# Sums of squares of the norms: ones-matmuls per block, or fp32 adds on GpSimd and one ones-matmul per norm

## The edit

For each RMS norm ScalarE squares the eight channel blocks in fp32, the first into an accumulator (the buffer that later holds the reciprocal root), the others into two rotating fp32 buffers. GpSimd adds them, the last add writes bf16, and one matmul with ones sums over the partitions. The norms of the mixer side and of the first FFN take the two buffers `ntmp` that `apply` also uses; the final norm has two of its own. LayerNorm's sum and sum of squares are added up likewise, in `meanb` and `varb`, and the VectorE copies to bf16 are gone. A PSUM bank is taken only when the sum is complete.

```diff
--- before.py
+++ after.py
@@ -285,7 +285,7 @@
         ACT = Eng("act", newsem("s_act"), True)
         DVE = Eng("dve", newsem("s_dve"), True)
         SP = Eng("sp", newsem("s_sp"), False)
-        PL = Eng("pool", newsem("s_pool"), False)
+        PL = Eng("pool", newsem("s_pool"), True)
 
         ones_bf = sb("ones", [128, 128], BF16)
         vecs = sb("vecs", [128, NV])
@@ -316,8 +316,9 @@
         ntmp = [sb(f"ntmp{k}", [128, T]) for k in range(2)]
         rstd_m = sb("rstdm", [128, T])
         rstd_o = sb("rstdo", [128, T])
-        xsq = [sb(f"xsq{k}", [128, T], BF16) for k in range(4)]
-        xsqo = [sb(f"xsqo{k}", [128, T], BF16) for k in range(2)]
+        sqb = sb("sqb", [128, T], BF16)
+        sqbo = sb("sqbo", [128, T], BF16)
+        sqo = [sb(f"sqo{k}", [128, T]) for k in range(2)]
         with ExitStack() as e1:
             sb1 = lambda name, shape, dt=F32: e1.enter_context(nc.sbuf_tensor("sb_" + name, shape, dt))
             hidB = sb1("hidB", [128, FC, T], BF16)
@@ -355,7 +356,7 @@
         r_hid = [RL(FC), RL(FC)]
         hids = [hidA, hidB]
         r_fs = RL(NFS); r_rs = RL(NRS); r_cs = RL(NCS)
-        r_sgf = RL(2); r_ntmp = RL(2); r_rm = Res(); r_ro = Res(); r_xsq = RL(4); r_xsqo = RL(2)
+        r_sgf = RL(2); r_ntmp = RL(2); r_rm = Res(); r_ro = Res(); r_sqb = Res(); r_sqbo = Res(); r_sqo = RL(2)
         r_ux = RL(4); r_gy = RL(4); r_xr = RL(2); r_xrb = RL(2); r_ab = RL(2); r_mb = RL(2); r_bt = RL(2)
         r_ub = RL(4); r_urep = Res(); r_cvb = Res(); r_cvsq = Res(); r_mean = Res(); r_var = Res(); r_sgm = Res()
         mixer_res = r_ux + r_gy + r_xr + r_xrb + r_ab + r_mb + r_bt + r_ub + [r_urep, r_cvb, r_cvsq, r_mean, r_var, r_sgm]
@@ -600,20 +601,36 @@
             return [act(dst[:], ps[:, bank, :], AF.Ln, [r_bank[bank]], [r_dst], bias=EPS, scale=scale, tset="E"),
                     act(dst[:], dst[:], AF.Exp, [r_dst], [r_dst], scale=-0.5, tset="E")]
 
-        def stats(xt, r_xt, sq, r_sq, name, bank, before=None):
-            n = len(sq)
-            pend = []
+        def add(out, a, b, reads, writes):
+            return Op(PL, lambda h: [h.tensor_tensor(out=out, in0=a, in1=b, op=ALU.add)], reads, writes, 1.15)
+
+        def accum(st, src, r_src):
+            sq, r_sq, name, acc, r_acc, accb, r_accb, k = st
+            st[7] = k + 1
+            if k == 0:
+                yield act(acc[:], src, AF.Square, [r_src], [r_acc])
+                return
+            q = nxt(name, 2)
+            yield act(sq[q][:], src, AF.Square, [r_src], [r_sq[q]])
+            if k < 7:
+                yield add(acc[:], acc[:], sq[q][:], [r_sq[q]], [r_acc])
+            else:
+                yield add(accb[:], acc[:], sq[q][:], [r_sq[q], r_acc], [r_accb])
+
+        def stat_m():
+            return [ntmp, r_ntmp, "ntmp", rstd_m, r_rm, sqb, r_sqb, 0]
+
+        def stat_o():
+            return [sqo, r_sqo, "sqo", rstd_o, r_ro, sqbo, r_sqbo, 0]
+
+        def total(st, bank):
+            return mm(bank, [(ones_bf[:], st[5][:])], [st[6], r_ones])
+
+        def stats(xt, r_xt, st, before=None):
             for fc in range(8):
                 if before is not None:
                     yield before(fc)
-                q = nxt(name, n)
-                yield act(sq[q][:], xt[:, fc, :], AF.Square, [r_xt[fc]], [r_sq[q]])
-                pend.append((q, fc))
-                if len(pend) == n:
-                    f0 = pend[0][1]
-                    yield mm(bank, [(ones_bf[:], sq[q0][:]) for q0, _ in pend], [r_sq[q0] for q0, _ in pend] + [r_ones],
-                             first=(f0 == 0), last=(fc == 7))
-                    pend = []
+                yield from accum(st, xt[:, fc, :], r_xt[fc])
 
         def apply(xt, r_xt, hi, gs, sh, r_gsv, r_shv):
             pend = []
@@ -651,9 +668,11 @@
                     got = yield lambda: hpool.take(1)
                     hslot[t] = got[0]
                     yield lambda: normlock.take(1)
+                    st = stat_m()
+                    yield from stats(xs[si], r_x[si], st)
                     got = yield lambda: bankM.take(1)
                     bank = got[0]
-                    yield from stats(xs[si], r_x[si], xsq, r_xsq, "xsq", bank)
+                    yield total(st, bank)
                     yield rstd_ops(rstd_m, r_rm, bank, 1.0 / D)
                     bankM.give(bank)
                     if t == 0:
@@ -948,13 +967,24 @@
                           bias=vecs[:, V_CONVB + c:V_CONVB + c + 1], scale=0.5, cost=0.7)
                 bankM.give(b)
                 yield copy(ub[:, c, 0:30], ub[:, c, T:T + 30], [], [r_ub[c]], 0.17)
+            cx = [ux[:, c, 3:3 + T] for c in range(4)]
+            yield act(varb[:], cx[0], AF.Square, [r_ux[0]], [r_var])
+            for c in range(1, 4):
+                if c == 1:
+                    yield add(meanb[:], cx[0], cx[1], [r_ux[0], r_ux[1]], [r_mean])
+                elif c == 2:
+                    yield add(meanb[:], meanb[:], cx[2], [r_ux[2]], [r_mean])
+                else:
+                    yield add(cvb[:], meanb[:], cx[3], [r_ux[3], r_mean], [r_cvb])
+                yield act(sgm[:], cx[c], AF.Square, [r_ux[c]], [r_sgm])
+                if c < 3:
+                    yield add(varb[:], varb[:], sgm[:], [r_sgm], [r_var])
+                else:
+                    yield add(cvsq[:], varb[:], sgm[:], [r_sgm, r_var], [r_cvsq])
             got = yield lambda: bankM.take(2)
             bs, bq = got
-            for c in range(4):
-                yield copy(cvb[:], ux[:, c, 3:3 + T], [r_ux[c]], [r_cvb])
-                yield act(cvsq[:], ux[:, c, 3:3 + T], AF.Square, [r_ux[c]], [r_cvsq])
-                yield mm(bs, [(ones_bf[:], cvb[:])], [r_cvb, r_ones], first=(c == 0), last=(c == 3))
-                yield mm(bq, [(ones_bf[:], cvsq[:])], [r_cvsq, r_ones], first=(c == 0), last=(c == 3))
+            yield mm(bs, [(ones_bf[:], cvb[:])], [r_cvb, r_ones])
+            yield mm(bq, [(ones_bf[:], cvsq[:])], [r_cvsq, r_ones])
             yield act(meanb[:], ps[:, bs, :], AF.Copy, [r_bank[bs]], [r_mean], scale=1.0 / 512, cost=0.6)
             yield act(varb[:], ps[:, bs, :], AF.Square, [r_bank[bs]], [r_var], scale=1.0 / 512, cost=0.6)
             yield stt(varb[:], ps[:, bq, :], 1.0 / 512, varb[:], ALU.mult, ALU.subtract, [r_bank[bq]], [r_var], 0.69)
@@ -996,9 +1026,11 @@
                 got = yield lambda: hpool.take(1)
                 hi = got[0]
                 yield lambda: normlock.take(1)
+                st = stat_m()
+                yield from stats(xt, r_xt, st)
                 got = yield lambda: bankM.take(1)
                 bank = got[0]
-                yield from stats(xt, r_xt, xsq, r_xsq, "xsq", bank)
+                yield total(st, bank)
                 yield rstd_ops(rstd_m, r_rm, bank, 1.0 / D)
                 bankM.give(bank)
                 yield from apply(xt, r_xt, hi, gs2, sh2, [r_gs2, r_gs2], [r_sh2, r_sh2])
@@ -1008,9 +1040,7 @@
                 yield lambda: ("R", i) in flags and ("C", i) in flags
                 k0 = NCT * i + 6
                 yield lambda: normlock.take(1)
-                got = yield lambda: bankM.take(1)
-                sbank = got[0]
-                pend = []
+                st = stat_m()
                 oev = []
 
                 def oevict(items):
@@ -1018,9 +1048,7 @@
                         yield stt(xt[:, oc, :], ps[:, b, :], gt2[:, oc:oc + 1], xt[:, oc, :], ALU.mult, ALU.add,
                                   [r_bank[b], r_gt2], [r_xt[oc]])
                         bankM.give(b)
-                        q = nxt("xsq", 4)
-                        yield act(xsq[q][:], xt[:, oc, :], AF.Square, [r_xt[oc]], [r_xsq[q]])
-                        pend.append((q, oc))
+                        yield from accum(st, xt[:, oc, :], r_xt[oc])
                 for oc in range(8):
                     k = k0 + oc // 2
                     yield cring.has(k)
@@ -1030,14 +1058,12 @@
                     yield proj(b, sl, r_sl, oc % 2, hi)
                     if oc % 2 == 1:
                         cring.done(k)
-                    for (q, o) in pend:
-                        yield mm(sbank, [(ones_bf[:], xsq[q][:])], [r_xsq[q], r_ones], first=(o == 0), last=False)
-                    pend = []
                     yield from oevict(oev)
                     oev = [(b, oc)]
                 yield from oevict(oev)
-                for (q, o) in pend:
-                    yield mm(sbank, [(ones_bf[:], xsq[q][:])], [r_xsq[q], r_ones], first=False, last=(o == 7))
+                got = yield lambda: bankM.take(1)
+                sbank = got[0]
+                yield total(st, sbank)
                 hpool.give(hi)
                 yield rstd_ops(rstd_m, r_rm, sbank, 1.0 / D)
                 bankM.give(sbank)
@@ -1055,9 +1081,11 @@
                     yield flag(("x3c", t, 0))
                 si = xslot2[t]
                 xt, r_xt = xs[si], r_x[si]
+                st = stat_o()
```

(3 more changed lines are left out.)

## The program it belongs to

```python
def rmsnorm(x, g):
    return x * lax.rsqrt(jnp.mean(x * x, axis=-1, keepdims=True) + 1e-6) * g

def layernorm(x, g, b):
    mu = jnp.mean(x, axis=-1, keepdims=True)
    var = jnp.mean(jnp.square(x - mu), axis=-1, keepdims=True)
    return (x - mu) * lax.rsqrt(var + 1e-6) * g + b

mod = silu(c) @ w_mod + b_mod                      # sh, sc, gt of each sub-layer
h = ada_rmsnorm(x, g_ffn1, sh1, sc1)
x = x + 0.5 * gt1 * swiglu_ffn(h, w_ffn1_in, w_ffn1_out)     # hidden width 2816

h = ada_rmsnorm(x, g_mix, sh2, sc2)
u_val, u_gate, u_x, u_y = split(h @ w_in, 4)                 # 512 channels each
y_conv = silu(layernorm(conv31(u_val * sigmoid(u_gate)), ln_g, ln_b))
y_rnn  = gelu(u_y) * rg_lru(conv4(u_x))
x = x + gt2 * (concatenate([y_conv, y_rnn]) @ w_out)

h = ada_rmsnorm(x, g_ffn2, sh3, sc3)
x = x + 0.5 * gt3 * swiglu_ffn(h, w_ffn2_in, w_ffn2_out)
return ada_rmsnorm(x, g_final, f_shift, f_scale)
```

## Baseline

| | before |
|---|---|
| time, median of 3 | 2527.22 us (2520.13 to 2544.75) |
| time of the profiled execution | 2541.48 us |
| its span (slowest core) | 2539.9 us |
| spans of the 8 cores | 2509.7 to 2539.9 us |
| TensorE busy | 2361.8 us (93%), 11392 matmuls |
| VectorE, ScalarE busy | 966.7 us, 970.3 us (38% each) |
| GpSimd busy | 89.4 us (4%), 174 instructions |
| granted TensorE clock, mean of each core | 0.969 to 0.981 |

### Profiler output for the unedited kernel

The page is one execution under the profiler, slowest core; times in us unless marked ns, Lnnn a source line. Parts: engine busy times, 40 slices in busy tenths (PEclk is TensorE's granted clock), DMA queues, the critical chain, the costliest instruction groups (busy, mean ns, idle before and its releaser), DMA issues.

```text
span 2539.9 us, 33851 instructions; the slowest of 8 cores (2509.7 to 2539.9 us)
## 1 busy us (share of the span) xinstructions
PE 2361.8 (93%) x11392; PEld 1046.1 (41%) x11392; DVE 966.7 (38%) x1565; ACT 970.3 (38%) x1469; POOL 89.4 (4%) x174
## 2 busy tenths in 40 slices
PE   0999899998999599999999999999999999999996
PEld 0444344443444243434444444434444444444442
DVE  4321224333433135335335345345345354354121
ACT  3210322201310254454444546556447455464222
POOL 0000000000000000000000000000000000000000
PEclk9999888999999799999999999999999999999998
DMA  8787698779876767854654655554556446444452
GB/s 251 174 185 159 167 255 173 174 164 265 225 182 188 235 160 182 224 168 141 228 167 140 213 164 178 183 162 154 200 176 207 153 151 205 150 152 157 147 185 91
DMA packets 126632, 459.62 MB, mean 181 GB/s; under 512 B 16912, under 2 KB 33680, under 8 KB 122640
## 3 DMA queue, kind: packets, MB, share of 16 engines
q1 hardware_dynamic: 111344, 348.14, 43.3%
q0 software_dynamic: 15120, 109.32, 20.0%
HBM read 431.05 MB, written 75.50 MB: 199 GB/s over the span
## 4 chain that ended last, share of the span: by engine, by line
PE 85%; ACT 6%; DMA 5%; issue 2%; DVE 1%; SPq 1%; ACTq 0%; POOL 0%; DVEq 0%; POOLq 0%
PE ps L421 83%; ACT L398 2%; PE ps L912 2%; DMA sb_fs<-b 2%; DMA sb_cs<-wmod 1%; DMA sb_rs<-wmod 1%; DMA sb_cs<-bm 1%; ACT sb_hb L398 1%; ACT sb_sgf L398 1%; DVE sb_ntmp L401 0%; ACT sb_mbuf L398 0%; SPq L902 0%; ACT sb_xsq L398 0%; ACT sb_rstdm L398 0%; DVE sb_junk L569 0%
## 5 line engine op out<-in xcount | busy, mean ns | idle before, releaser
L421 PE MATMUL ps<-sb_hb,sb_fs 128*128 128x512 bf16 x5632 | 1277.9, 388 | 81.7 <-ACT sb_sgf L398 41.9
L421 PEld LDWEIGHTS ps<-sb_hb,sb_fs 128*128 128x128 bf16 x5632 | 558.3, 100 | 787.3 <-issue 207.3
L421 PE MATMUL ps<-sb_hidA,sb_fs 128*128 128x512 bf16 x2288 | 510.1, 380 | 2.9 <-ACT sb_sgf L398 2.4
L398 ACT ACTIVATE sb_sgf<-ps 128x512 f32<-128x512 f32 x352 | 207.2, 591 | 640.6 <-PE ps L421 617.3
L405 DVE TENSOR_TENSOR sb_hidA<-ps,sb_sgf 128x512 bf16<-128x512 f32 x286 | 197.4, 691 | 541.8 <-PE ps L421 345.9
L421 PEld LDWEIGHTS ps<-sb_hidA,sb_fs 128*128 128x128 bf16 x2288 | 223.6, 98 | 273.1 <-issue 9.6
L421 PE MATMUL ps<-sb_hb,sb_cs 128*128 128x512 bf16 x1024 | 240.6, 382 | 3.8 <-DMA sb_cs<-bm 3.8
L398 ACT ACT_TABLE_LOAD x122 | 156.5, 1283 | 180.9 <-PE ps L421 163.7
L398 ACT ACTIVATE sb_xsq<-sb_x 128x512 bf16<-128x512 f32 x192 | 110.9, 621 | 194.7 <-DVE sb_x L401 94.0
L401 DVE SCALAR_TENSOR_TENSOR sb_x<-ps,sb_gth,sb_x 128x512 f32<-128x512 f32 x128 | 95.9, 749 | 233.3 <-PE ps L421 233.2
L401 DVE SCALAR_TENSOR_TENSOR sb_ntmp<-sb_x,sb_gs,sb_rstdm 128x512 f32<-128x512 f32 x192 | 137.4, 746 | 106.7 <-ACT sb_rstdm L398 95.8
(11 more groups left out here) (80 smaller groups left out, 1059.7 us busy)
## 6 DMA issues: line engine op xcount, KB each, us to landing
sb_fs<-b SPq DMA_DIRECT2D x396, 512.0 KB, 4.1
sb_cs<-bm SPq DMA_DIRECT2D x80, 512.0 KB, 4.3
sb_x<-x POOLq DMA_DIRECT2D x16, 2048.0 KB, 15.5
sb_cs<-wmod SPq DMA_DIRECT2D x52, 512.0 KB, 9.2
sb_rs<-wmod SPq DMA_DIRECT2D x36, 512.0 KB, 11.1
sb_urep<-sb_ub SPq DMA_DIRECT2D x256, 67.5 KB, 2.1
sb_fs<-w POOLq DMA_DIRECT2D x33, 512.0 KB, 9.2
b<-sb_fs SPq DMA_DIRECT2D x33, 512.0 KB, 8.2
```

The source lines that it names most:

```text
L398: return Op(ACT, lambda h: [h.activation(out=out, in_=in_, func=func, **kw)], reads, writes, cost, tset)
L421: out.append(h.matmul(ps[:, bank, :], lhsT=l, rhs=r, start=(first and k == 0), stop=(last and k == n - 1)))
```

## Measured

New time over old: 0.9929, so faster.

| | before | after |
|---|---|---|
| median of 20 runs each | 2526.18 us | 2506.47 us |
| ratio to before | | 0.9929, 95% interval 0.9900 to 0.9959 |
| profiled execution: time; spans of the 8 cores | 2541.48 us; 2509.7 to 2539.9 us | 2521.25 us; 2489.6 to 2519.6 us |

The account below looks back on a forecast made before the run. The prediction took TensorE to bound the kernel where the change acts: 2527 us less 51 us for removed matmuls plus 9 us for the adds' effects gives 2485 us, range 2462 to 2518 us; faster by over 1% had 0.73.

Parts of the forecast that it names:

- TensorE bounds the kernel, and 272 matmuls are 59 us, of which 51 us were counted as gain: TensorE busy 93% of the span; 272 ones-matmuls at 0.216 us go; counted 8 us up to 990 us, 43 us after.
- the 9 us for all that the adds give back: Loss set against the 51 us gain: about 6 us for longer chains of squares, about 3 us for delayed evictions.
- together about 6 us: Chains grow some 4 us each, counted in full at the start and before the last tile's stretch; one add at the end.
- about 3 us more: ScalarE, held up in its queue by squares waiting for adds, delays some evictions.
- GpSimd is no bottleneck: 272 adds on an engine 4% busy, estimated at 0.8 to 1.5 us each, under 410 us in all.
- The way to slower: Adds queue behind GpSimd's DMA issues, ScalarE stands still, 32 norms lose 2.5 us each beyond the gain: 2555 us; slower by over 1%: 0.10.
- Port between VectorE and GpSimd: Vector instructions with two SBUF operands may wait for a port that GpSimd holds; no size given, no row showed it.

Follow-up runs that it names:

- The five orders tried: The changed kernel with the scheduling model told 1.00, 1.15 (the change itself), 1.30, 1.36 or 1.60 us per add; ratios to before 0.9969, 0.9929, 0.9817, 0.9784, 0.9925.

## Afterwards

### Why the prediction was wrong: the adds gave back some 30 us, not 9

- **Main cause.** The removed matmuls were worth what was forecast, but the GpSimd adds that replace them took most of it back in the order in which the queues were written. With all but 56 of the 272 adds cut to 8 columns and every queue kept in its order, the mean span of cores 4 to 7 fell from 2495.9 to 2465.8 us, 30 us. That is the level of the kernel before with its ones-matmuls shortened and no adds at all (2465.3 us).
- **TensorE bounds the kernel, and 272 matmuls are 59 us, of which 51 us were counted as gain: right.** With 272 ones-matmuls of the kernel before cut to 8 columns and nothing else touched, TensorE's busy time fell by 52.5 us and the time by 46 us (ratio 0.9816). The short matmuls still took about 6 us of TensorE (58.7 less 52.5), so 46 and 6 make an estimate of 52 us for matmuls that are gone.
- **The step that failed** is the 9 us for all that the adds give back: "together about 6 us" for the longer chains and "about 3 us more" for ScalarE held up. Measured in their place were some 30 us (23 us by the ratios, 0.9836 against 0.9929, with an interval of 0.9777 to 0.9895 that one execution with two cores at a lower clock widens; without it the kernel took 2473.5 us against 2506.3, 33 us less). On one core with complete records it came as 22.0 us of waits for sums and 12.2 us of TensorE busy time with the same matmuls; the mean granted clock there was 0.979 with full adds and 0.982 with narrow ones.
- **Where the 9 us were too small.** The forecast counted the longer chains at the start, in one bubble and at the end. At the end of the third pair of tiles in the first FFN, some 790 us into the span, the changed kernel is 9 us behind the kernel before and 12 us behind itself with narrow adds; behind that point it is another 18 us behind itself with narrow adds. The first FFN matmul shows a chain: it stands behind seven adds in a row of 1.27 us each and starts at 67.65 us, with six of the seven narrow at 62.99 us.
- **The order of the queues was taken as given.** The list scheduler lays all queues out anew when the operations change. With the same operations, full adds included, and one cost in its model changed (1.36 us per add in place of 1.15 us), the kernel took 2469.76 us, ratio 0.9784 against 0.9929: 37 us faster. The five orders tried spread over 47 us (ratios 0.9784 to 0.9969). So the time of the change is partly the luck of one order. The better order gains behind the third pair (34 us) and next to nothing ahead of it (1 us), where all five orders with full adds end later than the kernel before. The 30 us of the adds and the 37 us of the order overlap and are not to be added.
- **How an order costs.** When ScalarE's burst of two table loads and four exponentials (6 us from the first load to the gate's result) falls on the first half of an FFN, TensorE runs out of PSUM banks and waits 3.7 us; after one such stop the granted clock was 0.60 over 7 us. When the burst falls on the second half, TensorE doesn't notice. With full adds, the two orders with ratios under 0.982 had 18.7 and 28.7 us of waits for gates, none over 2.0 us; the three with ratios over 0.992 had 45.8 to 59.8 us, with waits of 3.7 us. This goes with the ranking of the orders, but no run moved a burst alone. It is not what the change lost: the stops are there in the kernel before too (41.2 us of waits for gates), and with narrow adds as well (46.9 us).
- **GpSimd is no bottleneck: right; the price was in its range.** An add took 1.36 us in the mean, 369 us for all 272; 0.8 to 1.5 us had been estimated. By the Trainium skill, GPSIMD Engine Reference, section 3.1, a two-tensor operation takes some 2.6 cycles per element on GpSimd; at the 1.2 GHz that the section reckons with, that is an estimate of 512 x 2.6 / 1.2 = 1.11 us, without dispatch, for which it gives GpSimd no figure. The trace is 0.16 us above that: the median of the adds into the accumulator of the norms is 1270 ns.
- **The way to slower** (adds queued behind GpSimd's DMA issues) did not come about: GpSimd waited for ScalarE's squares before its adds (210.1 us before those of the main norms), not for its DMAs.
- **Port between VectorE and GpSimd: seen, and small.** VectorE's instructions with two SBUF inputs got longer where adds run beside them (the scan 1281 to 1554 ns in the mean); VectorE's busy time rose by 38 us though 13 us of copies are gone. The best order has the same burden, 1006.6 us of VectorE time against 1005.2 us, and is 37 us faster; up to the end of the third pair, where narrow adds gained 12 us, VectorE's busy time was 272.9 us with full adds and 270.9 us with narrow ones. The Trainium skill, SBUF — State Buffer, section Who interferes with whom, says that such instructions contend with a GpSimd instruction that reads SBUF, and that those with at most one SBUF input don't, unless they run in a two-port mode. The traces agree with the first part, and for a product of PSUM and SBUF (691 and 690 ns) with the second; a `TENSOR_SCALAR` on one SBUF tile (`sb_mbuf`) went from 427 to 578 ns, and which mode it ran in no trace here shows.

### What to carry to other kernels

When a program places its operations by a scheduling model, an edit is two changes, the operations and the order. Separate them: shrink the operation in place with the queues kept, and reorder with the operations kept; then compare both part by part, since they can gain in different places. Count work that moves to an idle engine by the chains that it lengthens, not by that engine's load. When TensorE time is freed, look at what the next engine does in bursts; a table switch is best placed where TensorE needs nothing from it.

### What the hardware showed that was not expected

- A stop of TensorE of 3.7 us was followed by a granted clock of 0.60 over 7 us; in the order without the stop the 6 us behind the same burst ran at 1.00. By the steady 0.216 us per matmul the 20 matmuls of those 7 us took 2.7 us longer, on top of the 3.7 us (an estimate). Of the waits of 1.1 to 1.6 us on the same core, each was followed by 6 us at 1.00.
- A GpSimd add of two fp32 tiles of 128x512 into the norms' accumulator took 1.26 us at least, 1.27 us in the median and up to 2.31 us, there with a VectorE instruction on two SBUF inputs beside it; with 8 columns it took 0.20 to 0.34 us in the mean of a group.
- With 272 ones-matmuls cut from 512 to 8 columns TensorE's busy time fell by 52.5 us, out of the 58.7 us that they are reckoned at: about 0.02 us was left for each (an estimate).
